# Hybrid encoder block on eight cores: the product of the two channel-mixing halves computed by GpSimd instead of VectorE

### What is the reference?

```python
def conv_ffn(h, w_up, w_dw, b_dw, w_down):
    u = causal_dwconv(h @ w_up, w_dw, b_dw)      # width 3, along the sequence
    val, gt = jnp.split(u, 2, axis=-1)
    return (jax.nn.gelu(gt) * val) @ w_down
...
    h = rms_norm(x, g_pre_ffn[l]) * (1.0 + sc_f) + sh_f
    y = conv_ffn(h, w_up[l], w_dw_ffn[l], b_dw_ffn[l], w_down[l])
    x = x + gt_f * rms_norm(y, g_post_ffn[l])
```

### What was edited?

The function `product` moves from VectorE's list to GpSimd's, with its three waits and its operands unchanged, and the semaphore is renamed. On GpSimd it stands ahead of the corrections in the step `up`; on VectorE it stood behind the first-column correction. The waits of ScalarE (in `c_act`) and TensorE (in `c_pe`) now name the new semaphore.

```diff
             def c_pool(pool):
+                def product(n):
+                    pool.wait_ge(*gelu_act.at(n))
+                    if n == 0:
+                        pool.wait_ge(*yT_dve.at(63))
+                    elif n == 20:
+                        pool.wait_ge(*o_made.at(NB - 1))
+                    if n >= NPR:
+                        pool.wait_ge(*dn_pe.at((n - NPR) // 22, 3))
+                    a = acc_of(n)
+                    pool.tensor_tensor(out=pr[n % NPR], in0=a[:, 1, :], in1=a[:, 0, :], op=ALU.mult).then_inc(
+                        *pr_pool.tick(n))
...
-                    elif k == "up" and c in (10, 21) and mt + 1 < NS:
+                    elif k == "last":
+                        product(22 * mt + c)
+                    elif k == "up":
+                        if mt or c:
+                            product(22 * mt + c - 1)
+                        if c not in (10, 21) or mt + 1 == NS:
+                            continue
...
                         elif n >= 2:
-                            act.wait_ge(*pr_dve.at(n - 2 if n < 4 else n - 3))
+                            act.wait_ge(*pr_pool.at(n - 2 if n < 4 else n - 3))
...
                         dve.tensor_tensor(out=a[:, :, 0:2], in0=a[:, :, 0:2], in1=corr[:, :, c, :],
                                           op=ALU.add).then_inc(*fix.tick(n))
-                        if n:
-                            product(n - 1)
-                    elif k == "last":
-                        product(22 * mt + c)
```

More of the change, by code:

```diff
@@ L1086, in _build_nc @@
             gelu_act = mark("gelu_act")
-            pr_dve = mark("pr_dve")
+            pr_pool = mark("pr_pool")
             dn_pe = mark("dn_pe")
@@ L1359, in c_pe @@
                                 if c == 0 and half == 0 and cc >= 18:
-                                    pe.wait_ge(*pr_dve.at(22 * mt + cc))
+                                    pe.wait_ge(*pr_pool.at(22 * mt + cc))
                                 if mt == 0 and cc in (0, 16):
@@ L1363, in c_pe @@
                                 if c == 0 and half == 0 and cc == 0:
-                                    pe.wait_ge(*pr_dve.at(22 * mt + 17))
+                                    pe.wait_ge(*pr_pool.at(22 * mt + 17))
                                 mm = pe.matmul(bank(4 + 2 * (c % 2) + half),
@@ L1442, in c_dve @@
             def c_dve(dve):
[L1443 to L1453, removed]
                 dve.memset(corr[:].rearrange("p h c t -> p (h c t)"), 0.0).then_inc(*f_const.tick(0))
```

### Where does the old version spend its time?

One profiled execution on the slowest core, in us unless ns is written; L12 is line 12 of the kernel. 1 busy time (PEld: TensorE's weight loads), 2 busy tenths in 40 slices (PEclk: granted clock), 3 DMA queues, 4 the chain that ended last, 5 costly groups with the idle time before them and its releaser, 6 DMA issues.

```text
span 2353.5 us, 34710 instructions; the slowest of 8 cores (2340.0 to 2353.5 us)
## 1 busy us (share of the span) xinstructions
PE 1916.6 (81%) x10356; PEld 867.8 (37%) x10548; DVE 1419.4 (60%) x2816; ACT 1048.0 (45%) x1892; POOL 435.7 (19%) x578
## 2 busy tenths in 40 slices
PE   0568478578857739999997988989898989899898
PEld 0223233224422214444443433434343434344343
DVE  1566038476757814454443686776768585858584
ACT  1355366367734613333332453544435353536252
POOL 0222682926602100111100000000000000000000
PEclk9989799879977569999998999999999999999999
DMA  9995237567774896899988761212121221212111
GB/s 216 204 285 133 65 88 141 106 136 150 157 142 93 161 205 158 162 177 165 174 130 233 231 192 41 72 46 68 41 77 49 72 54 54 72 48 65 50 37 54
DMA packets 368631, 282.70 MB, mean 120 GB/s; under 512 B 294848, under 2 KB 326976, under 8 KB 364992
## 3 DMA queue, kind: packets, MB, share of 16 engines
q1 hardware_dynamic: 300400, 224.37, 36.6%
q0 software_dynamic: 68048, 56.10, 16.3%
HBM read 209.12 MB, written 67.63 MB: 118 GB/s over the span
## 4 chain that ended last, share of the span: by engine, by line
PE 43%; DVE 7%; DMA 5%; issue 5%; ACT 2%; POOL 1%; SPq 1%; DVEq 0%; ACTq 0%; POOLq 0%
PE ps_all L1346 15%; PE ps_all L1365 13%; PE ps_all L1281 8%; PE ps_all L1312 3%; DMA x1s<-sb_xbuf 3%; PE ps_all L1296 2%; PE ps_all L1299 2%; DVE sb_acc L1551 2%; DVE sb_acc L1546 1%; DVE sb_gbuf L1452 1%; DMA sb_xbuf<-x 1%; DVE sb_GP L1551 1%; POOL sb_nst L1241 1%; ACT sb_crep L1409 1%; DMA sb_h2T<-sb_crep 1%
## 5 line engine op out<-in xcount | busy, mean ns | idle before, releaser
L820 ACT ACTIVATE sb_P<-sb_sc,sb_mn 128x640 bf16<-128x640 f32 (+4 forms) x256 | 200.0, 791 | 149.6 <-DVE sb_mn L935 124.1
L1281 PE MATMUL ps_all<-sb_hC,sb_R 128*128 128x512 bf16 x1002 | 235.7, 386 | 20.4 <-DMA sb_hC<-hTs 19.2
L1346 PE MATMUL ps_all<-sb_h2T,sb_R 128*128 128x512 bf16 x753 | 176.5, 391 | 37.9 <-DVE sb_acc L1551 26.6
L935 DVE CUSTOM_DVE_ANT_1 sb_sc<-ps_all,sb_nbias 128x640 f32<-128x640 f32 x196 | 157.8, 818 | 65.6 <-ACT sb_P L820 37.6
L1346 PE MATMUL ps_all<-sb_xbuf,sb_R 128*128 128x512 bf16 x753 | 173.4, 387 | 27.8 <-DVE sb_acc L1551 17.7
L1365 PE MATMUL ps_all<-sb_R,sb_gbuf 128*128 128x512 bf16 x799 | 188.0, 379 | 0.9
L1427 ACT ACTIVATE sb_acc<-ps_all,sb_colv 128x512 f32<-128x512 f32 x236 | 182.6, 774 | 0.0
L1546 DVE SCALAR_TENSOR_TENSOR sb_acc<-ps_all,sb_colv,sb_acc 128x511 f32<-128x511 f32 x236 | 167.8, 743 | 8.0 <-ACT sb_acc L1427 6.6
L1423 ACT ACTIVATE sb_tail<-ps_all 128x2 f32<-128x2 f32 x352 | 60.5, 172 | 236.1 <-PE ps_all L1346 224.9
L1551 DVE SCALAR_TENSOR_TENSOR sb_acc<-ps_all,sb_colv,sb_acc 128x510 f32<-128x510 f32 x236 | 164.7, 739 | 0.0
L730 PE MATMUL ps_all<-sb_hB,sb_wqkv 128*128 128x512 bf16 x475 | 133.8, 429 | 36.1 <-DMA sb_hB<-hTs 25.6
(11 more groups left out here) (170 smaller groups left out, 3327.1 us busy)
## 6 DMA issues: line engine op xcount, KB each, us to landing
sb_rbuf<-x1s SPq DMA_DIRECT2D x64, 512.0 KB, 3.6
sb_xa<-x SPq DMA_DIRECT2D x32, 512.0 KB, 5.8
sb_xbuf<-x SPq DMA_DIRECT2D x32, 512.0 KB, 5.8
x1s<-sb_xbuf SPq DMA_DIRECT2D x32, 512.0 KB, 7.6
out<-sb_rbuf SPq DMA_DIRECT2D x32, 512.0 KB, 2.6
wupb<-w_up POOLq DMA_DIRECT2D x16, 704.0 KB, 12.4
sb_R<-w_ada SPq DMA_DIRECT2D x8, 1024.0 KB, 18.2
hTs<-sb_hT SPq DMA_DIRECT2D x8, 1024.0 KB, 7.6
```

The source lines that it names most:

```text
L820: act.activation(out=P[m % NP][:, (b % 2) * w:(b % 2 + 1) * w], in_=sc[n % NSC][:, 0:n1 + n2], func=AF.Exp, scale=-1.0, bias=mn[:, b:b + 1 ...
L935: dve.tensor_tensor_reduce(out=dst, in0=src, in1=table, op0=ALU.add, op1=ALU.min, scale=1.0, scalar=first, accum_out=low).then_inc(*S_dve. ...
L1281: mm = pe.matmul(bank(2 * (n % 2) + half), lhsT=wg[:, dc, half * D + b * 128:half * D + (b + 1) * 128], rhs=hC[a % 2][:, dc, :], start=(dc ...
L1346: mm = pe.matmul(bank(2 * (n % 2) + half), lhsT=wup[c][:, dc, half, :], rhs=h2T[mt % 2][:, dc, :], start=(dc == 0), stop=(dc == 7))
```

### How long did it take before?

| what | us |
|---|---|
| median of 3 runs | 2358.81 |
| the three runs | 2356.55, 2358.81, 2597.99 |
| the profiled execution, its own time | 2355.07 |
| its span on the slowest core (core 4, shown in all rows) | 2353.5 |
| spans of the eight cores | 2340.0 to 2353.5 |
| channel mixing on core 4, from the first `up` to the end | 1323.7 to 2353.5 |

### Faster or slower?

New time over old: 0.9895, so faster.

| what | before | after |
|---|---|---|
| median of all runs, us | 2358.81 | 2562.29 |
| runs that count (see below), us | 2352.44 to 2363.41 | 2328.54, 2336.74 |
| ratio after/before, 95% interval | | 0.9895, 0.987 to 0.992 |
| profiled execution, us | 2355.07 | 2328.54 |
| its slowest core's span, us | 2353.5 (core 4) | 2327.0 (core 1, shown in all rows) |

Three of the five executions of the changed kernel (2562.29 to 2584.11) were disturbed on one die of the chip, which moves the median and says nothing of the change; they, the 2597.99 of the kernel before and others like them are left out of every ratio in this document and of the times of experiment 3. The change makes the kernel 1.05% faster, 25 us, less than the 2% that count as a difference here. The forecast was 2332, and no change by more than 2%.

The account below looks back on a forecast made before the run. TensorE bounds the channel mixing, idling 9.74 us a tile for VectorE around norms. Savings of 25.7 less 0.5 at the end take 2355.07 to 2329.9 profiled, median 2332, range 2316 to 2358.

Parts of the forecast that it names:

- rate for the three small idle times: Ahead of `up` 11, 14, 17: VectorE's three units and a norm take 11.50 us against TensorE's 10.36; about 1.1 wait.
- latency for the fourth: Ahead of `up` 20: DMA transpose and eight scalings take 9.73 us from norm to TensorE's start; about 6.0 idle stays.
- The walk from T: From L1427's start for the second half-unit ahead of a norm: correction at T + 2.84, norm T + 2.91, 0.96 us won.
- The saving a tile: Channel mixing: four idle times save 0.80, 0.95, 0.96 and 0.96, 3.67 us a tile; seven tiles with norms give 25.7.
- The product: On GpSimd, taken as 1.15 us from L682, running from T + 1.39 to T + 2.54, hidden except the very last.
- The margin of the correction: First-column correction on VectorE starts at T + 2.84, GpSimd's product is over at T + 2.54: 0.30 us to spare.
- rival A: A slow GpSimd product, 2.16 us, holds the correction back by 0.71; about 2351, or 2353 as median; chance 0.08.
- The end: Only the very last product is bare: TensorE already waits 0.43 us for it, and it comes 0.46 later.
- Sharing of SBUF: VectorE instructions with both operands in SBUF and GpSimd ones exclude each other, taps do not; cost nothing, margins of 0.3.
- Rival C: The granted clock stays up behind the shorter idle time ahead of `up` 20: 2332 - 12 = 2320; chance 0.08.
- D: Nothing won: the chain behind the norm grows by what is saved; 2356 us; chance 0.06.
- B: Any VectorE instruction is shut out while a GpSimd product runs, VectorE's unit becomes 3.85 us; 2427; chance 0.08.

Follow-up runs that it names:

- experiment 3: Kernel before, with the product ahead of each norm emitted behind the norm's two instructions, still on VectorE: 2351.45 and 2351.98 us.
- experiment 7: Kernel before, with each product computed twice in a row on VectorE, with a wait between: 2451.44 us in one run.
- 8: Kernel before, products on VectorE, norms behind `up` 6, 9, 12 and 15, scalings behind `up` 18 and 19: 2327.62 us median, ratio to before 0.9847.
- 6: Changed kernel with only even units' products on GpSimd, odd ones back on VectorE: 2337.7 us median, ratio to the kernel before 0.9935.
- experiment 1: Changed kernel, eight scalings and their transpose wait moved from the fourth norm to behind `up` 18 and 19's corrections: 2293.9 us median, ratio to before 0.9741.
- 2: Kernel before, products on VectorE, eight scalings and their wait moved behind the corrections of `up` 18 and 19: 2315.96 us median, ratio 0.9829.
- experiment 5: Changed kernel, scalings behind `up` 18 and 19, norms behind `up` 6, 9, 12 and 15: 2283.04 us median, ratio to the kernel before 0.9708.
- experiment 4: Changed kernel with each product computed twice in a row on GpSimd, with a wait between: 2388.56 us in one run.

### Why the prediction came out

- **The bound** was read rightly: rate for the three small idle times (experiments 3, 7 and 8; 6 agrees), latency for the fourth (1, 2 and 5).
- **What goes and what stays**: near nothing ahead of `up` 11, 14 and 17 was expected and found (some 0.2 each). Ahead of `up` 20 some 6.0 was expected, 5.93 measured. The walk from T gave the correction at T + 2.84 and the norm at T + 2.91; they came at T + 2.86 and T + 2.93.
- **The saving a tile**, 3.67, was a little large: seven tiles gave 25.2 against 25.7, but not evenly. The first gave 4.96, since two idle times of its own, ahead of `up` 5 and 6, fell too (2.92 and 3.16 to 2.22 and 2.55; the prediction had put units outside the groups of a norm at nothing). The six others gave 3.4. The restarts alone account for 3.65 there; 0.25 is lost again in the slow stretch from `up` 20 to the first `dn` (15.78 to 16.03), a difference between two single executions that no run explains.
- **The product** was mis-sized: 1.27, not 1.15, and it starts 0.20 behind the gelu's end, not 0.10. The margin of the correction, which was to be 0.30, is 0.09. It held. A product 0.1 us dearer would have met the correction there (an estimate from these times); rival A was nearer than its 0.08 suggests.
- **The end** was to lose 0.46; the last wait grew by 0.60.
- **Sharing of SBUF**: as the prediction had it, taps free, instructions with both operands in SBUF shut out. It left L1530 at "perhaps"; experiment 4 shows it shut out (1.68 against 0.75), experiment 1 the scalings (2.34 against 1.37 for four). The Trainium skill (SBUF — State Buffer, SBUF: two separate sides) has that lock for two-port modes too, and these rows agree. In the changed kernel neither meets a product in the second tile's chain (L1536 is over at T + 4.61, the next product starts at T + 4.95), so it cost nothing there.
- **The clock** stayed as low behind 5.93 us as behind 6.92: 0.77 against 0.78. Rival C did not come. D (nothing won) and B are refuted by the result and by the taps' 0.74.
- **The sum** was right to 1.4 us for the profiled execution (2329.9 against 2328.54), in part by luck: 2.1 us of the 26.5 lie ahead of the code that changed, and 0.8 at the end stand against 0.5.

### What carries over to other kernels?

Compare an engine's work with the bottleneck's over the period that repeats (here three units and one norm: 11.50 against 10.36), not its share of the span. Work moved off it pays only down to the bottleneck's pace; half of this change brought 2.1 of its 3.4 us a tile, and what then remains is the latency of one chain, which offloading shortened by 0.95 and a change of order took away. Before giving GpSimd long instructions, list VectorE's instructions without an operand in PSUM and see where the two meet: those wait until GpSimd's instruction ends.

### What did the runs show of the hardware?

- A product of two f32 operands in SBUF into bf16, 128x512, takes GpSimd 1.27 us, and VectorE 0.69 with nothing beside it. L682, with one bf16 operand and on 32 partitions, took 1.15.
- The exclusion goes both ways and is not only for two operands. GpSimd's product lasts 1.72 instead of 1.27 when it starts inside the norm's L1540 (experiment 4, at 1511.68), and VectorE's scalings of bf16 with one operand in SBUF wait for GpSimd too.
- The granted clock fell from 1.00 (2.4 GHz) to about 0.8 over 8 to 9 us behind every idle time of 5.9 to 8.0 us that was looked at. Below that the length of one idle time does not decide it. It fell behind 2.08 (experiment 7, 0.81 from 1808.00 to 1817.00), 2.23 (experiment 1, from 1889.8 on) and 2.45 (experiment 4). It stayed at 1.00 behind most idle times of 2.09 in experiment 7, behind 2.47 in a later tile of experiment 4 and behind 3.16 in the first tile of the kernel before. The two kinds side by side, from the timelines of experiment 7 and of the kernel before (16 matmuls take 3.61 at the higher level):

```profile
1807.98 5.30 PE L1347 MATMUL ps_all<-sb_xbuf,sb_hC 128*128 128x512 bf16 x16 [2.08 <-DVE sb_acc L1555]
```

```profile
1366.51 3.61 PE L1346 MATMUL ps_all<-sb_h2T,sb_aC 128*128 128x512 bf16 x15 [3.16 <-DVE sb_GP L1551]
```

  What tells them apart is open. In experiment 5 TensorE's tile is 7.7 us shorter than after the change, of which 5.7 was idle time; most of the rest should be the clock (0.77 over 9 us loses some 2.1, an estimate).
